# Discarded products on TensorE between the turns of a seam and ahead of each preloaded product block

### Which function is being tuned?

```python
def swiglu(x, w_gate, w_up, w_down):
    return (jax.nn.silu(x @ w_gate) * (x @ w_up)) @ w_down

def second_block(x, ...):
    h = x
    for layer in range(2):
        ...
        f = swiglu(rmsnorm(h, nw[0]), ffn_w_gate[layer, 0], ffn_w_up[layer, 0], ffn_w_down[layer, 0])
        h = h + 0.5 * rmsnorm(f, nw[1])
        u = rmsnorm(h, nw[2])
        m = even_mixer(u, ...) if layer % 2 == 0 else odd_mixer(u, ...)
        h = h + rmsnorm(m, nw[3])
        f = swiglu(rmsnorm(h, nw[4]), ffn_w_gate[layer, 1], ffn_w_up[layer, 1], ffn_w_down[layer, 1])
        h = h + 0.5 * rmsnorm(f, nw[5])
    return h
```

### Which lines change?

A new helper issues products of the identity with 512 columns of the constant table in float32 and throws their results away. It is called at the beginning of each preloaded product block (four products into bank 7; in `project` only where `raw` was given), ahead of each tile's transposes in a seam (two products into that tile's bank, once the tile's rows have been read; at the first tile only in `even_post` and `odd_post`), and behind the last turn of a seam (three products into bank 0).

```diff
@@ project: @block.tensor
             pe.sem_inc(mm, 1)
+            if loaded:
+                keep_busy(k, 7, 4)
             for part in walk:
@@
+def keep_busy(k, bank, times):
+
+    for _ in range(times):
+        k.nc.tensor.matmul(k.ps[:, bank, :], k.c("ident"), k.table[:, 0:BANK], start=True, stop=True)
+
@@ Seam.tensor
         for t in range(NT):
+            if t or self.ready is None:
+                pe.wait_ge(self.product_ok, t + 1)
+                pe.wait_ge(self.squares, t + 1)
+                keep_busy(self.k, 2 * t, 2)
             pe.wait_ge(self.xn_v if t % 2 else self.xn_s, t // 2 + 1)
             for i in range(KD):
                 last = nc.tensor.transpose(self.banks(t)[:, i, :], self.xn[:, t % 2, i * P:(i + 1) * P], self.k.c("ident"))
             last.then_inc(self.turned, 1)
+        pe.wait_ge(self.low_ok, 1)
+        keep_busy(self.k, 0, 3)
```

### Where does the old version spend its time?

The page is one execution under the profiler, slowest core; times in us unless marked ns, Lnnn a source line. Parts: engine busy times, 40 slices in busy tenths (PEclk is TensorE's granted clock), DMA queues, the critical chain, the costliest instruction groups (busy, mean ns, idle before and its releaser), DMA issues. The chain is left out here.

```text
span 3705.8 us, 43953 instructions
## 1 busy us (share of the span) xinstructions
PE 3125.1 (84%) x17862; PEld 2422.8 (65%) x17862; DVE 1317.9 (36%) x1626; ACT 1016.5 (27%) x1332; POOL 213.9 (6%) x180
## 2 busy tenths in 40 slices
PE   4996765877758999897877999899989868679999
PEld 0994562323226888776766888688879645578887
DVE  3226742111114332344444331433233546433322
ACT  2114520000013221334223221322133435422222
POOL 0001000000000000100101000100010007210000
PEclk8997977999978999897888999899989989889999
DMA  8213148999973332220013332333222200213332
GB/s 327 80 50 138 38 173 334 427 427 427 428 297 89 91 101 93 78 83 1 2 62 87 102 92 101 80 95 97 99 72 91 70 12 1 69 57 102 95 98 85
DMA packets 299330, 486.30 MB, mean 131 GB/s; under 512 B 15297, under 2 KB 259484, under 8 KB 283838
## 3 DMA queue, kind: packets, MB, share of 16 engines
q1 hardware_dynamic: 294394, 466.82, 35.8%
q10 hardware_dynamic: 2500, 9.23, 0.6%
q0 software_dynamic: 2304, 8.39, 0.6%
HBM read 457.13 MB, written 27.28 MB: 131 GB/s over the span
## 5 line engine op out<-in xcount | busy, mean ns | idle before, releaser
L393 PE MATMUL psum_banks<-u_high,f_ffn_w_high 128*128 128x512 f32 x1408 | 551.8, 392 | 31.1 <-DVE f_ffn_w_low L2501 31.1
L394 PE MATMUL psum_banks<-u_low,f_ffn_w_high 128*128 128x512 f32 x1408 | 550.7, 391 | 0.0
L395 PE MATMUL psum_banks<-u_high,f_ffn_w_low 128*128 128x512 f32 x1408 | 550.6, 391 | 0.0
L2501 DVE TENSOR_TENSOR f_ffn_w_low<-weight_pieces,f_ffn_w_high 128x2048 fp32r<-128x2048 f32 x132 | 302.2, 2292 | 407.2 <-ACT f_ffn_w_high L2466 407.2
L2466 ACT ACTIVATE f_ffn_w_high<-weight_pieces 128x2048 fp32r<-128x2048 f32 x132 | 251.3, 1906 | 331.8 <-PE psum_banks L395 322.1
L393 PEld LDWEIGHTS psum_banks<-u_high,f_ffn_w_high 128*128 128x128 f32 x1408 | 266.4, 189 | 88.4 <-DVE f_ffn_w_low L2501 32.7
L394 PEld LDWEIGHTS psum_banks<-u_low,f_ffn_w_high 128*128 128x128 f32 x1408 | 266.5, 189 | 55.1
L395 PEld LDWEIGHTS psum_banks<-u_high,f_ffn_w_low 128*128 128x128 f32 x1408 | 266.1, 189 | 55.5
L1825 PE MATMUL psum_banks<-expert_ring,experts_x_t 128*64 128x512 f32 x1024 | 243.9, 633 | 39.7 <-DMA expert_ring<-in_expert_w_up 38.3
L393 PE MATMUL psum_banks<-f_ffn_w_high,f_hidden_high 128*128 128x512 f32 x704 | 274.2, 390 | 3.6 <-issue 3.6
L395 PE MATMUL psum_banks<-f_ffn_w_high,f_hidden_low 128*128 128x512 f32 x704 | 273.9, 389 | 0.0
(11 more groups left out here) (625 smaller groups left out, 5412.9 us busy)
## 6 DMA issues: line engine op xcount, KB each, us to landing
expert_ring<-in_expert_w_gate SPq DMA_DIRECT2D x32, 2048.0 KB, 35.2
expert_ring<-in_expert_w_up SPq DMA_DIRECT2D x32, 2048.0 KB, 36.3
expert_ring<-in_expert_w_down SPq DMA_DIRECT2D x32, 2048.0 KB, 40.4
weight_pieces<-in_ffn_w_gate SPq DMA_DIRECT2D x88, 512.0 KB, 4.0
weight_pieces<-in_ffn_w_up SPq DMA_DIRECT2D x88, 512.0 KB, 5.3
weight_pieces<-in_ffn_w_down SPq DMA_DIRECT2D x88, 512.0 KB, 4.1
entry_w<-in_w_ada SPq DMA_DIRECT2D x24, 1024.0 KB, 18.3
weight_pieces<-in_odd_w_in SPq DMA_DIRECT2D x20, 1024.0 KB, 5.3
```

The lines of the kernel that those rows point to most:

```text
L393: nc.tensor.matmul(out, lhs.high, rhs.high, start=start, stop=False, skip_group_check=True)
L394: nc.tensor.matmul(out, lhs.high, rhs.low, start=False, stop=False, skip_group_check=True)
L395: return nc.tensor.matmul(out, lhs.low, rhs.high, start=False, stop=stop, skip_group_check=True)
L2501: nc.vector.tensor_tensor(w.low[:, j], raw[:, j], w.high[:, j].bitcast(F32), ALU.subtract).then_inc(w_low, 1)
```

### How fast was the old version?

| what | value |
|---|---|
| time, median of 3 runs | 3709.95 us (3709.57 to 3710.76) |
| the profiled execution: time | 3707.65 us |
| the profiled execution: span | 3705.8 us |
| mean granted clock of TensorE | 0.918 of full |
| TensorE busy (PE) | 3125.1 us, 84% |
| VectorE busy (DVE) | 1317.9 us, 36% |
| ScalarE busy (ACT) | 1016.5 us, 27% |
| GpSimd busy (POOL) | 213.9 us, 6% |

### What was expected?

The prediction took TensorE to be waiting, not the limit, where the change acts, and paying in clock. Seams 4.5 us plus block starts 4 us gave 8.5 us gained: 3701 us, range 3693 to 3709 us.

### Faster or slower?

About level: a run takes 0.41% less time than it did.

The kernel with the change takes 3696.76 us (median of 6 runs, 3692.22 to 3703.58); the kernel before takes 3710.36 us beside it (6 runs, 3709.1 to 3718.13). The ratio is 0.9959, with a 95% interval of 0.9947 to 0.9972: 0.4% faster, 10 to 20 us. The profiled execution has a span of 3696.2 us against 3705.8 us, and a mean granted clock of 0.933 against 0.918. TensorE's busy time went *up*, from 3125.1 to 3192.9 us: it does more work, and the kernel ends earlier.

The account below looks back on a forecast made before the run.

Parts of the forecast that it names:

- 8.5 us forecast: Whole kernel: total gain forecast, 4.5 us from the seams and 4 us from the block starts.
- the first products run at half speed and lose about 1.7 us: Start of the block behind a seam, before the change: 3.5 us at a clock of 0.50 lose about 1.7 us.
- 5 seams x 0.9 us = 4.5 us: Seams: nearly continuous TensorE work brings the clock up by the last turn, gaining 0.9 us in each of five.
- forecast to run beside its split: Behind a seam's last turn: three discarded products run while its split is made, adding almost nothing to the path.
- The price of a discarded product: Every discarded product: 0.58 us at the higher clock, 0.8 us in a group partly at the lower one.
- the four products end some 2.5 us before the split is ready: Ahead of a block's first product: four discarded products take 2.3 to 3.2 us, then idle about 2.5 us.
- only 40% of six blocks would gain, 4 us: Block starts: of nine preloaded blocks, the six besides the output projections give about 40% of their possible gain, 4 us.
- the three output projections hardly suffer before: Starts of the three output projections: little lost to the low clock before the change, so no gain counted there.
- The way to the other side: Clock stays at 0.50, discarded products delay turns 0.5 us, block starts 1 us: 11 us, 3721 us; slower by over 0.2%: 0.06.

### Why was the prediction right, and where it was not?

Forecast were 3701 us (3693 to 3709) and a gain; measured were 3696.76 us against 3710.36 us, 0.9959 with 0.9947 to 0.9972. The direction and the range held. The gain was 1.6 times the 8.5 us forecast by the medians (13.6 us), and several steps were wrong: what was expected of the seams didn't come, and the blocks gave far more than expected. That the sum fell into the range is in part luck. (f0 to f3 are the four feed-forward parts in their order; a turn is eight transposes.)

**Main cause.** The gain is clock, paid back in the first products of the five blocks behind a seam with turns: 9.8 us in the profiled executions. Before, TensorE waited 7 us (at f2 10 us) for the first split weights behind a seam, the clock stood at 0.50 from the seam on, and the first 3.5 to 5.5 us of products ran at 1.2 GHz. With the change it is at work almost without a gap, and the products start at 2.4 GHz. The proof is the kernel with every discarded product in its place but 16 columns wide: ratio 0.9997 (0.9988 to 1.0006), no gain, with a mean granted clock of 0.917 against 0.918 before and 0.933 with the change. The Trainium skill's page "TensorE: Matmul & The Clock Gate", section "Part 1: The HAM clock gate (the "warmup" mystery)", says that "the default state is throttled, and activity releases the throttle"; by that rule it is activity that counts and not useful work, and these runs agree.

**The step "the first products run at half speed and lose about 1.7 us" was right.** The first 24 products of a block behind a seam took 7.28, 7.56 and 7.58 us before and 5.58, 5.57 and 5.89 us with the change, 1.7 to 2.0 us less (for the odd mixer's first block, whose products are narrower, 4.81 and 2.93 us). In the last feed-forward part, f3, the loss was greater. The windows of the kernel before there show why, 12 records in 5 us at 0.50:

```profile
3335.00:3340.00 5.00, 4.99 (x12) 3.93 (x13) 2.15 (x1) 0.73 (x1) 0.00 (x0) 0.50 0.79 211
3340.00:3341.00 1.00, 1.00 (x5) 0.81 (x4) 0.00 (x0) 0.00 (x0) 0.00 (x0) 0.81 1.22 292
```

Some 5 us at half speed lose about 2.5 us, and 2.55 us is what that part gained.

**The term "5 seams x 0.9 us = 4.5 us" was wrong: it came out as nothing.** It took the faster last turn of each seam for clear gain, with almost nothing added ahead of it. The turns do take 1.04 us instead of 1.97 us, as forecast. But from a seam's first turn to the next block's first product the kernel with the change lost 0.34, 0.92 and 0.46 us at the three seams inside a feed-forward part, and gained 0.63 and 0.66 us at the two in stages of their own: 0.43 us lost in all. In a feed-forward seam the first two discarded products run at the lower clock for 3.02 us right behind the first turn. The second turn then starts 4.34 us behind the first instead of 1.64 us, and the last 9.52 us behind it instead of 8.48 us (numbers of f0's seam). And the three discarded products behind the last turn, forecast to run beside its split, end 0.26 us after that split; the block behind begins to split its weights 0.69 us after it instead of 0.45 us. So 1.04 us ahead of the last turn and 0.24 us behind it were paid for a turn that is 0.93 us shorter. How much it is depends on the execution: in two other kernels with the same products in f0's seam the clock didn't fall behind its first turn, and that seam took 16.78 us, against 17.85 us with the change and 17.51 us before.

**The price of a discarded product was too low.** I took 0.58 us by dividing the busy time of a float32 group by its count of records. It costs 0.86 us at 2.4 GHz and more at 1.2 GHz, since every product stands there as two records. From the low price followed the step "the four products end some 2.5 us before the split is ready", and from that the estimate that only 40% of six blocks would gain, 4 us. (Even at 0.58 us each the four would have ended about 2 us before the first product, since the block begins only 4.3 us before it.) In truth four take 3.67 us and leave 0.45 to 0.68 us of idle, and the clock did not fall: four of the five blocks behind a seam had the full clock from the discarded products on, and at the fifth, f2, it was back 0.7 us before the first product. The five gained 1.70, 1.95, 1.71, 1.88 and 2.55 us there, 9.8 us. At f2 0.68 us of that went to a first product that came late; that loss is part of the 0.92 us above. So the term of 4 us measured 9.8 us there. This error and that of the seams went opposite ways, which is the luck in the number.

**The statement that "the three output projections hardly suffer before" was wrong.** Before the change their first 24 products took 4.39, 4.32 and 4.54 us; at the full clock, as in one later execution of the odd one, 24 such products took 2.83 us. The windows of the odd one show the lower clock there, before and with the change:

```profile
3214.00:3217.00 3.00, 3.00 (x15) 3.00 (x16) 0.00 (x0) 0.00 (x0) 0.00 (x0) 0.50 0.66 214
```

```profile
3208.00:3211.00 3.00, 3.00 (x16) 3.00 (x15) 0.00 (x0) 0.00 (x0) 0.00 (x0) 0.50 0.77 255
```

They lost 1.5 to 1.7 us each, and still the change gave them little: 0.52 us at the first mixer's, 0.84 us at the even layer's and 0.07 us at the odd layer's. No seam with discarded products goes ahead of them, so the four begin at 1.2 GHz and take 5.1 us or more. At the odd layer's they left 1.86 us of idle, and the clock fell again half a microsecond into the block; in one other execution it held there behind 2.73 us of idle, so the length of the gap alone doesn't settle it. Without the discarded products ahead of these three and of f0 (which gained 0.78 us) the kernel had a ratio of 0.9964 (0.9952 to 0.9976), so those blocks give the smaller part of the gain.

**What the prediction did not see is that the two parts need each other.** With the products ahead of the blocks alone the ratio was 0.9990 (0.9981 to 1.0000): at f1 they begin at 1.2 GHz, last 5.98 us and delay the first product by 1.3 us. With those in the seams alone it was 0.9985 (0.9975 to 0.9995): at f1 4.56 us of idle follow, and the clock falls as the products come. Over the five seams and the first 24 products of the blocks behind them the profiled executions gained 2.25 us with the block products alone, 1.70 us with the seam products alone, and 9.31 us with both (9.24 us in a second execution). The intervals of the whole kernel's times are too wide to show it as surely.

**The way to the other side** that I named, a clock that stays low while the discarded products delay everything, at 3721 us, did not come about. With the block products alone its delay is there (6.5 us over the five blocks behind a seam), but the clock comes up during them, and no time was lost.

Left open: the stretches above give about 11 us in the profiled executions, and these two differ by 9.55 us in all. Executions also differ by some microseconds in the pace of a projection's products, in which the change may have a part (last section); how the rest divides isn't known.

### What carries over to other kernels?

Where TensorE waits for several microseconds between stretches of dense products, look at the granted clock of the first products behind the wait: if it is 0.50, discarded products in the wait can buy it back. Here it paid where they bridged the wait nearly without a gap and ended about when the real operands were ready: either half alone gave 1.7 to 2.3 us of 9.3 us. Price them by the time between starts at each clock and not by the length of one record, since started at the low clock four of them last over 5 us instead of 3.67 us and can delay what they are to help. To see whether such a gain is really clock, shrink the filler and keep its waits.

### What did the runs show that I had not expected?

Products of 256 columns have two paces at the full clock. In four projections with such products (the odd input projection and the three output projections), 30 us of continuous work hold 257 in some executions and 267 in others (one showed 268); from start to start a product takes 0.1178 or 0.1133 us. Over the eight profiles of this study (the kernels before and after the change, and one of each experiment), 9 of the 32 stretches had the slow pace, spread over all four projections and six of the profiles. It costs 0.0044 us a product: 3.4 us over the 768 products of the odd input projection, and 3.4 or 1.7 us in an output projection. In the profile with the change it fell on the odd input projection, where it costs more than the 2.47 us by which the odd mixer's stretch grew, and on the first mixer's output projection.

All nine slow stretches stand behind discarded products. Of the stretches with the 512-column ones ahead of the block 8 of 16 were slow, with the 16-column ones 1 of 4, and without any 0 of 12. So the change may well make the slow pace likelier, and then it loses there a part of what it gains: if half of such stretches are slow, about 5 us an execution, an estimate from these counts and costs. The same kernel showed both paces at the same projection in two executions, so it isn't forced; what chooses the pace wasn't found. The kernel before varies between 3704.57 and 3717.72 us over 28 runs, though none of its four stretches was slow in the one execution that was profiled.

The second surprise was how float32 products are recorded: each discarded product stands as two records of 0.43 us between starts at 2.4 GHz, so a busy time divided by the count of records falls well short of its price: 0.57 us for the 170 records here, where a product takes 0.86 us at the full clock and 1.14 us on average.
